# One more up unit beside the expert choice, paced gathers, stored groups in four loads, and two token differences moved to VectorE

**Profiler page.** How to read it: one execution, slowest core, us unless ns; L and a number is a source line. 1 busy time by engine, 2 the same in 40 slices (tenths; PEclk the granted TensorE clock), 3 DMA queues, 4 the chain that set the end, 5 groups by cost and what they waited for, 6 DMA issues and landing times. The chain is left out here.

```text
span 2781.5 us, 41478 instructions
## 1 busy us (share of the span) xinstructions
PE 2705.4 (97%) x16047; PEld 2275.7 (82%) x16047; DVE 1763.6 (63%) x2961; ACT 1042.4 (37%) x1526; POOL 575.0 (21%) x433
## 2 busy tenths in 40 slices
PE   9999999999999999899889999989999999999998
PEld 7665788877778888799889999867977888788887
DVE  4665559999633333477667777656555555487777
ACT  4246323336522222333323334241343443344434
POOL 0200025652300001178773330202300000000000
PEclk9999999999999999999999999999999999999999
DMA  4433747886799997689789993311013343123332
GB/s 153 154 91 88 215 132 220 227 231 242 290 306 262 285 262 269 209 284 332 252 308 352 324 317 128 106 53 46 3 32 108 100 127 106 46 91 100 105 98 76
DMA packets 275882, 495.91 MB, mean 178 GB/s; under 512 B 20993, under 2 KB 169473, under 8 KB 274466
## 3 DMA queue, kind: packets, MB, share of 16 engines
q1 hardware_dynamic: 253218, 426.93, 48.8%
q0 software_dynamic: 22528, 67.19, 6.9%
HBM read 433.24 MB, written 127.93 MB: 202 GB/s over the span
## 5 line engine op out<-in xcount | busy, mean ns | idle before, releaser
L167 ACT ACTIVATE weights_hi<-weights_raw 128x1024 fp32r<-128x1024 f32 x447 | 469.6, 1054 | 511.9 <-PE psum L209 221.7
L175 DVE TENSOR_TENSOR weights_lo<-weights_raw,weights_hi 128x1024 fp32r<-128x1024 f32 x379 | 466.3, 1233 | 215.2 <-ACT weights_hi L167 214.4
L195 PE MATMUL psum<-inner_hi,weights_hi 128*128 128x384 f32 x1024 | 348.7, 340 | 24.6 <-DVE weights_lo L175 12.7
L209 PE MATMUL psum<-up_operand_hi,weights_hi 128*128 128x512 f32 x928 | 361.8, 390 | 4.4 <-POOL weights_lo L175 2.5
L209 PE MATMUL psum<-up_operand_hi,weights_lo 128*128 128x512 f32 x928 | 365.3, 394 | 0.0
L209 PE MATMUL psum<-up_operand_lo,weights_hi 128*128 128x512 f32 x928 | 363.4, 392 | 0.0
L195 PE MATMUL psum<-inner_lo,weights_hi 128*128 128x384 f32 x1024 | 347.3, 339 | 0.0
L195 PE MATMUL psum<-inner_hi,weights_lo 128*128 128x384 f32 x1024 | 347.2, 339 | 0.0
L209 PE MATMUL psum<-act_hi,weights_hi 128*128 128x512 f32 x696 | 277.3, 398 | 1.3 <-DVE weights_lo L175 0.7
L209 PE MATMUL psum<-act_lo,weights_hi 128*128 128x512 f32 x696 | 274.9, 395 | 0.0
L209 PE MATMUL psum<-act_hi,weights_lo 128*128 128x512 f32 x696 | 274.9, 395 | 0.0
(11 more groups left out here) (504 smaller groups left out, 5075.5 us busy)
## 6 DMA issues: line engine op xcount, KB each, us to landing
weights_raw<-in_u_experts SPq DMA_DIRECT2D x256, 512.0 KB, 6.1
values_by_expert<-in_u_experts SPq DMA_DIRECT2D x128, 512.0 KB, 5.8
ups_dram<-up_products SPq DMA_DIRECT2D x128, 256.0 KB, 2.8
weights_raw<-in_u_mlp SPq DMA_DIRECT2D x64, 512.0 KB, 3.5
gates_dram<-gates_stage SPq DMA_DIRECT2D x6, 4096.0 KB, 12.3
gates<-gates_dram SPq DMA_DIRECT2D x16, 1536.0 KB, 10.8
group<-ups_dram SPq DMA_DIRECT2D x16, 1536.0 KB, 13.3
weights_raw<-in_u_in SPq DMA_DIRECT2D x24, 512.0 KB, 4.5
```

The lines of the kernel that those rows point to most:

```text
L167: self.nc.scalar.activation(self.hi[slot][:, :, :], self.raw[:, slot, :].rearrange("p (c n) -> p c n", c=C), ACT.Copy).then_inc(self.hi_re ...
L175: eng.tensor_tensor(self.lo[slot][:, :, :], self.raw[:, slot, :].rearrange("p (c n) -> p c n", c=C), self.hi[slot][:, :, :].bitcast(F32), ...
L195: mm = self.nc.tensor.matmul(out, w[slot][:, c, :], a[:, c, :], start=first and c == 0 and n == 0, stop=last and c == C - 1 and n == 2)
L209: mm = self.nc.tensor.matmul(out, w[slot][:, c, :], a[:, j, 0:tokens], start=first and n == 1, stop=last and n == 3 * len(chunks))
```

**Old kernel.**

- median of 3 runs: 2787.08 us (2786.58 to 2793.11)
- the profiled execution: 2783.3 us, span of its instructions 2781.5 us
- granted TensorE clock, mean: 0.991
- TensorE busy: 2705.4 us, 97% of the span
- VectorE, ScalarE, GpSimd busy: 1763.6, 1042.4, 575.0 us
- moved by the DMA engines: 495.91 MB, mean 178 GB/s

**Task.**

```python
# first block: PEER, 128 x 128 = 16384 experts, 8 heads, 16 experts per head and token
q = (xb @ w_query).reshape(tb, 8, 2, 128)
s = jnp.einsum('thpd,hpnd->thpn', q, sub_keys)          # scores against two lists of 128 keys
top_s, top_i = lax.top_k(s, 16)                          # best 16 of each list
...                                                      # best 16 of the 16 x 16 sums: eid, gate
act = gelu(einsum('thkd,td->thk', expert_down[eid], xb))
out = einsum('thkd,thk->td', expert_up[eid], gate * act)
# second block: h = rms_norm(x); p = h @ w_in; then for the RWKV columns
p_rw = p_rw + (token_shift(p_rw) - p_rw) * mu_shift      # difference to the token before
```

**Patch.** Five edits: `UP_MORE = 1` moves one up unit from the tail to the choice (41 + 12 + 3 + 72 units). The acts are gathered in parts of 16 with two semaphores, one act per row after the first 32, and the row first. A group's stored products are loaded as four transfers of 384 KB, at d = 1, 2, 3 and 5. For group 1 its four loads are issued ahead of its gates, and its chunks are worked in iterations 3 to 7 (two each in 3, 4 and 5). The token differences of slabs 13 and 14 are taken by VectorE. `slot(k)` keeps the buffer parity right now that the count of units beside the choice is odd.

```diff
-UP_TAIL = C // 2
-LATE = UPS - TT * UP_TILE - UP_DENSE - UP_TAIL
+UP_MORE = 1
+UP_CHOICE = TT * UP_TILE + UP_MORE
+UP_TAIL = C // 2 - UP_MORE
+LATE = UPS - UP_CHOICE - UP_DENSE - UP_TAIL
-ACT_PARTS = [0, 32, 64, PICKS]
+ACT_PART = 16
...
+            def slot(self, k):
+                return (self.first + k) % 2
...
-                for k in range(TT * UP_TILE):
+                for k in range(UP_CHOICE):
                     weights.load(sp, k + RING, (weights.u0 + k) % RING, dram, index + k + RING)
                     ups.store(sp, None, k, None)
                     Values.place_next(sp)
...
+                for k in range(TT * UP_TILE, UP_CHOICE):
+                    ups.product(pe, k)
...
                     if tile == DENSE:
+                        up_steps(range(TT * UP_TILE, UP_CHOICE))
                         continue
...
+                for k in range(TT * UP_TILE, UP_CHOICE):
+                    weights.lo_step(pool, None, k + weights.AHEAD, None)
...
+            def next_chunks(g, d):
+                if g == 0:
+                    return {3: [0, 1], 4: [2, 3], 5: [4, 5], 6: [6], 7: [7]}.get(d, [])
+                return [d]
...
+                    def load_quarter(g, q):
+                        chunks = slice(2 * q, 2 * q + 2)
+                        if q == 0:
+                            for s in ups_stored:
+                                sp.wait_ge(s.sem, 16 * ((g + 1) * C // 2 + 1))
+                        sp.dma_start(group[g % 2][:, chunks, :], ups_dram[g * C + 2 * q:g * C + 2 * q + 2, :, 0:DT].rearrange("c p t -> p c t")).then_inc(group_loaded[g % 2].sem, 16)
+
                     def load_group(g):
-                        for s in ups_stored:
-                            sp.wait_ge(s.sem, 16 * ((g + 1) * C // 2 + 1))
-                        sp.dma_start(group[g % 2][:, :, :], ups_dram[g * C:(g + 1) * C, :, 0:DT].rearrange("c p t -> p c t")).then_inc(group_loaded[g % 2].sem, 16)
+                        for q in range(4):
+                            load_quarter(g, q)
...
                             if g == 0 and d == 0:
-                                load_gates(1)
                                 sp.wait_ge(w.unit_done.sem, w.done(LATE - 1))
                                 load_group(1)
+                                load_gates(1)
                             if d == 1 and g + 2 < EXPERT_GROUPS:
                                 sp.wait_ge(inner_lo_ready.sem, inner_lo_ready.at((g + 1) * C))
                                 if gated_later(g + 2):
                                     load_gates(g + 2)
-                                load_group(g + 2)
+                            if d in (1, 2, 3, 5) and g + 2 < EXPERT_GROUPS:
+                                load_quarter(g + 2, (1, 2, 3, 5).index(d))
...
                     def add_row(s):
-                        part = act_part(s)
-                        if s in ACT_PARTS:
-                            picked = slice(ACT_PARTS[part], ACT_PARTS[part + 1])
-                            dve.wait_ge(acts_gathered[part].sem, 16 * (picked.stop - picked.start))
+                        part = s // ACT_PART
+                        if s % ACT_PART == 0:
+                            picked = slice(s, s + ACT_PART)
+                            dve.wait_ge(acts_gathered[part % 2].sem, 16 * ACT_PART * (part // 2 + 1))
...
-                                    gate(g + 1, d)
+                                    for c in next_chunks(g, d):
+                                        gate(g + 1, c)
...
-                                inner_lo_step(g + 1, d)
+                                for c in next_chunks(g, d):
+                                    inner_lo_step(g + 1, c)
...
-                    for s in range(ACT_PARTS[1]):
+                    for s in range(2 * ACT_PART):
                         gather_act(s)
                     for s in range(ROWS, PICKS):
-                        for a in (ACT_PARTS[1] + 2 * (s - ROWS), ACT_PARTS[1] + 2 * (s - ROWS) + 1):
-                            if a < PICKS:
-                                gather_act(a)
                         gather_row(s)
+                        a = s - ROWS + 2 * ACT_PART
+                        if a < PICKS:
+                            if a % ACT_PART == 0:
+                                pool.wait_ge(factors_ready.sem, factors_ready.at(a // ACT_PART - 1))
+                            gather_act(a)
...
+            ON_VECTOR = range(RWKV_SLABS - 2, RWKV_SLABS)
...
                 def shift(n):
+                    if n in self.ON_VECTOR:
+                        if n - 2 not in self.ON_VECTOR:
+                            dve.wait_ge(shifted.sem, n - 1)
+                        dve.wait_ge(out_free.sem, self.free + RING + n + 1)
+                        nc.vector.tensor_tensor(self.diff[:, n % 2, :], rw[:, n, 0:T], rw[:, n, 1:T + 1], ALU.subtract).then_inc(shift_diff.sem, 1)
                     dve.wait_ge(shift_diff.sem, n + 2)
...
-                for n in range(RWKV_SLABS):
+                for n in range(self.ON_VECTOR[0]):
                     pool.wait_ge(out_free.sem, self.free + RING + n + 1)
```

More of the change, by code:

```diff
@@ L1318, in free_bank @@
                 pe.wait_ge(up_copied.sem, self.number(loop, k, per) + 1)
+            def slot(self, k):
+                return (self.first + k) % 2
             def product(self, pe, k):
                 self.free_bank(pe, None, k, None)
-                weights.multiply(pe, None, k, None, psum[:, self.bank + k % 2, :], (up_hi, up_lo)).then_inc(weights.unit_done.sem, 1)
+                weights.multiply(pe, None, k, None, psum[:, self.bank + self.slot(k), :], (up_hi, up_lo)).then_inc(weights.unit_done.sem, 1)
             def activate(self, act, loop, k, per):
-                turn = (self.first + k) // 2
+                turn, slot = (self.first + k) // 2, self.slot(k)
                 act.wait_ge(weights.unit_done.sem, weights.done(k) if loop is None else loop * per + weights.done(k))
-                act.wait_ge(ups_stored[k % 2].sem, 16 * (turn + 1) if loop is None else loop * (16 * per // 2) + 16 * (turn + 1))
-                nc.scalar.activation(self.buffer[:, k % 2, :], psum[:, self.bank + k % 2, :], ACT.Gelu).then_inc(up_copied.sem, 1)
+                act.wait_ge(ups_stored[slot].sem, 16 * (turn + 1) if loop is None else loop * (16 * per // 2) + 16 * (turn + 1))
+                nc.scalar.activation(self.buffer[:, slot, :], psum[:, self.bank + slot, :], ACT.Gelu).then_inc(up_copied.sem, 1)
             def store(self, sp, loop, k, per):
-                n = self.number(loop, k, per)
+                n, slot = self.number(loop, k, per), self.slot(k)
                 sp.wait_ge(up_copied.sem, n + 3)
-                sp.dma_start(ups_dram[n], self.buffer[:, k % 2, :]).then_inc(ups_stored[k % 2].sem, 16)
+                sp.dma_start(ups_dram[n], self.buffer[:, slot, :]).then_inc(ups_stored[slot].sem, 16)
         ups_flat = ups_dram.rearrange("b a (t e) -> (b a t) e", e=1)
@@ L2168, in build_program @@
         row_loaded = [sig(f"value_rows_loaded{k}") for k in range(ROWS)]
-        acts_gathered = [sig(f"sparse_acts_gathered{k}") for k in range(len(ACT_PARTS) - 1)]
+        acts_gathered = [sig(f"sparse_acts_gathered{k}") for k in range(2)]
         (rows, sparse_sum), _ = placed(home, ("value_row_ring", [P, ROWS, D], F32, 4), ("sparse_sum", [P, D], F32, 4))
@@ L2316, in gate_up @@
                         dve.wait_ge(up_copied.sem, late.number(None, k, None) + 3)
-                        chunk = up_buffer[:, k % 2, 0:DT].rearrange("p (b t) -> p b t", t=GT)
+                        chunk = up_buffer[:, late.slot(k), 0:DT].rearrange("p (b t) -> p b t", t=GT)
                         nc.vector.tensor_tensor(chunk, chunk, gate_tiles[gate_place(RAW_GROUPS + g)][:, :, c * GT:(c + 1) * GT], ALU.mult).then_inc(ups_gated.sem, 1)
```

39 lines of the change are left out of this document (19 added, 20 removed).

**After the run.** The kernel now needs 1.6% less time.

The changed kernel takes 2741.78 us (median of 4 runs, 2740.80 to 2750.95) against 2786.83 for the kernel before (4 runs). The ratio is 0.9841, with a 95% interval of 0.9815 to 0.9866. The prediction was 2748, with a range of 2740 to 2766. Measured once more on another chip it was 2744.61 against 2784.98, ratio 0.9859 (0.9843 to 0.9874). The profiled execution took 2740.8 us (before: 2783.3).

A forecast was written before the change was run, and what follows sets the result against it. TensorE, busy 2705.4 of 2781.5 us, was taken to bound the kernel. Gains 3.4 + 6.9 + 23.2 + 5.8 = 39.3 us off 2783.3 gave 2744; the median, 3.8 above, gave 2748, range 2740 to 2766.

The forecast's parts named there:

- One more up unit: Choice and tail: an up unit fills the 4.78 us idle gap; 3.4 us gained, bounds 0.9 and 6.5.
- First down units: First down units: low parts no longer wait behind group 1, unit 6's load still late; gain 6.9 us, bounds 2 and 9.0.
- Gathers: 1225 to 1445 us: one act per row lets GpSimd keep up, ending TensorE's seven waits; 24.2 us, 23.2 counted.
- Four loads for one group: Group loads: a unit's load stands behind 0.4 MB, not 1.6; cost none, gain inside the first down units' 2.1 us.
- Rival 2: Groups with gates: transfers bind at 351 GB/s, 35.0 us per group; 2758, chance 0.12.
- Slab end: Slabs' end: GpSimd's late arrival after its last instruction gets hidden; gain 5.8 us, bounds 0.3 lost and 6.7.
- rival 1: Slabs' end: the wait belongs to the meeting or next block, not GpSimd; gives back 6.1 us: 2754, chance 0.2.
- Rivals 3 and 4: 3: choice and first down units give nothing, 2755, chance 0.1. 4: transfers at much lower rate, slower, 2795, chance 0.03.

The follow-up runs named there:

- the run without it: Changed kernel with group 1 loaded behind its gates again and its chunks worked one by one from iteration 0, four loads kept: 2749.70 us, ratio 0.9885.
- whole groups: Changed kernel with each stored group as one transfer of 1.5 MB again, all at d = 1: 2752.61 us, ratio 0.9899.
- the gathers alone: Kernel before with only the gathers changed (parts of 16, one act per row, row first): 2762.48 us, ratio 0.9908.
- the memset: Changed kernel with one tiny unneeded memset (128x1) added on GpSimd after VectorE's last shift: 2748.36 us, one run.
- the first group alone: Kernel before with only group 1 ahead of its gates and its chunks in iterations 3 to 7, groups still one transfer: 2786.63 us, ratio 1.0001.
- the four semaphores: Kernel with the added GpSimd memset, its gathered acts signalled on four semaphores in turn instead of two: 2758.50 us, one run.

**Why the prediction was right, and where it wasn't.**

**The sum.** 39.3 us were predicted on the profiled execution and 42.5 measured. Of these, 3.2 lie ahead of the first down unit (3.4 predicted), 33.6 in the stretch (30.1), and 5.8 at the slabs' end (5.8): 4.9 of gap and 0.9 behind it, where the low clock costs 1.5 us now and cost 2.6.

**One more up unit.** Right in size. The gap at the choice's end is gone, the tail's gap is 3.55 where 3 to 4 was predicted, and the clock falls there. The waiter that I named is wrong: not the last activation behind a store, but GpSimd's 2.34 us low part behind a late load. I had written that the tail's parts are ready; the last one isn't.

**First down units.** 6.9 predicted, 8.1 by the run without it. The term mis-sized is unit 6's load. I had it at 1187.5 and 2.1 us of waiting. Its high part began at 1182.42, which in the time of the kernel before (3.2 us later at the first down unit) is 1185.6, and 0.4 us of waiting is left:

```profile
1182.42 1.06 ACT L169 ACTIVATE weights_hi<-weights_raw 128x1024 fp32r<-128x1024 f32 x1 [3.51 <-DMA weights_raw<-in_u_experts]
...
1184.80 0.44 PE L197 MATMUL psum<-inner_hi,weights_hi 128*128 128x384 f32 x1 [0.41 <-DVE weights_lo L177]
```

With whole groups it begins at 1187.26, 27.6 us behind the first down unit for 23.2, so the three quarters that no longer stand ahead of it are worth 4.5 us and not the 3.3 of my sum. What I missed is a condition: this gain exists only if GpSimd isn't the slow one. Alone it was worth nothing.

**Gathers.** The mechanism is right: seven TensorE waits and their low clock are gone. The size (23.2) holds only for the gathers and the four loads together, which gave 25.5 in the stretch; the gathers alone gave 15.8 there. By the median they gave 22.4: 15.8 and the 1.4 at the slabs' end leave some 5 us that I can't place, since the three other runs of that kernel are 6 to 8 us faster than the profiled one.

**Four loads for one group.** This is the step that failed: "Cost none, gain inside the 2.1 us above". It is worth 11.4 us of the stretch, with the first group's new order in place, of which some 6.6 are at unit 6 (4.4 of wait, 2.2 of clock), and 9.6 without that order. My sum had only the 3.3 us at unit 6, inside the 6.9, and nothing for any later unit. I argued from rates (383 GB/s) that the transfers fit, and they do fit: the total was never the limit. But the rate says nothing of what stands ahead of one load. I noted that a unit's load stands behind 0.4 MB rather than 1.6, and gave it no price behind unit 6. In the kernel before TensorE's later waits came with VectorE's waits for rows, and late loads didn't stand out; with the gathers paced they do. 3.15 MB ahead of one load, an estimated 8.5 us at 372 GB/s, are more than two units of 4.14 us. Rival 2 had the right resource but another mechanism, a lower rate of whole groups. The groups ran at 33.1 us, and without the spread loads the kernel takes 2752.6 or 2753.6, not its 2758.

**Slab end.** Right in mechanism and size, and rival 1 fell with the memset. That the sum came near was luck in one part: the gathers' 23.2 us were only to be had with the four loads, and these were in the change for a reason that I had priced at nothing.

**Rivals 3 and 4** had nothing for them: 3.2 and 8.1 us came, and the groups with gates run at 33.1 us.

**What to carry to other kernels.**

Before adding up gains along one path, ask what each would do if the others weren't there. As long as another engine sets when something is ready, time won ahead of it is waited away behind it: 6.4 us here (8.1 with the spread loads) became 0.4. When a part is tested alone, read in its trace that it is there and that no other is. In a shared queue, price a transfer by the bytes issued ahead of the first consumer that can't wait, not by the rate of the stage: here the same four transfers were worth 11 us when spread over five units, and nothing in a row. Let an engine that has issued indirect transfers do its last work early in the block.

**What the hardware showed that I had not expected.**

- GpSimd is 5.0, 6.4 or 7.6 us late at the end of a block with indirect transfers, when its 128 act gathers signal on 2, 3 or 4 semaphores. That is 1.2 to 1.4 us for each one more; its row gathers signal on seven others in all cases. What it does in that time no row shows, and that the seven cost as much wasn't tried. 2 x 1.3 or 9 x 1.3 would not give 5.0, so it isn't simply proportional. Three semaphores were seen in three kernels with the difference still on GpSimd (a gap of 8.70 us in each), two in two kernels, four in one run.
- The late up units ran at two speeds. These are the windows of the changed kernel's two profiles (length, TensorE busy and matmuls, clock, DMA share, GB/s), 2740.8 us first, then 2749.8:

```profile
870.00:970.00 100.00, 100.00 (x439) 1.00 0.94 275
```

```profile
870.00:970.00 100.00, 100.00 (x430) 1.00 0.92 273
```

TensorE shows no wait and the same granted clock, yet 2% fewer matmuls. From the first late unit to the first down unit it took 397.2 us and 404.9 us. That is 7.7 of the 9.0 us between these two profiles, and it is why the stretch behind it, equal to half a us, is the better yardstick. The profiles of the first group alone (430 matmuls in this window) and of the four semaphores (431) show it too, the other ten don't (438 or 439). The profile of the gathers alone has 439 and is still the slowest of its four runs, so this isn't all of the spread. The cause is open.
